# A second norm moved in among the output products, and the row of score maxima carried by a transfer

## The chip, the cores and the metric

The kernel runs on one core of one Trainium2 chip. The metric is the device time of one launch in microseconds; three runs of the kernel before gave 3368.09, 3373.2 and 3378.43 us, with a median of 3373.2 us.

## The reference, cut to what matters

Two layers work on 1152 tokens of width 1024: 128 context tokens and 1024 latent tokens, which share the weights and differ in their modulation. The parts of one layer that matter here:

```python
h = rms_norm(x, g1) * (1 + scale1) + shift1
# ... projections; attention in 12 heads (6 "gqa", 6 "mla"), softmax over the keys
out = jnp.concatenate([mla_out, fnet_out, gqa_out], axis=-1) @ w_out      # 1024 x 1024
x = x + gate1 * out
h = rms_norm(x, g2) * (1 + scale2) + shift2                               # the second norm
x = x + gate2 * ((silu(h @ w_gate) * (h @ w_up)) @ w_down)                # width 2816
```

All of it is in float32. The softmax subtracts the largest score of each query before the exponential.

## The kernel before, in words

Activations are kept transposed: `x` is 8 tiles of 128 features by 1152 tokens, and the tokens are cut into three thirds of 384 (`G = 3`, `GW = 384`). The first third holds the 128 context tokens and 256 latent ones, whose modulation differs, so an operation on it that uses the modulation takes two instructions (`halves`). A float32 product is made of three passes on fp32r parts (`mm3`, lines 1975 to 1977): each operand is split into a high part and the rest (`h_hi`, `h_lo`, `w_hi`, `w_lo`).

Every engine has its own program, written out by hand in order; semaphores alone tie them together. SyncE (SP) issues nearly all loads, ScalarE (ACT) the stores of what it evacuates, and GpSimd (POOL) splits the weights: each unit of 128x1024 takes a cast and a subtraction, after a wait for the load and for the slot, of which there are `RING = 6`. ScalarE and VectorE (DVE) share the evacuations.

**Attention.** The head loops are software-pipelined: while TensorE (PE) works on head y, it also makes scores of head y+1 with swapped operands (`max_scores`, line 2230), whose maxima per query VectorE reduces (`max_tile` and `max_join`, lines 1748 to 1756). This gives a column of 128 numbers for each of nine query tiles. `max_rows` (line 2319) turns each column, broadcast to 128 columns, by a transpose, so that every partition of PSUM holds the row of 1152 maxima. ScalarE copies 64 (gqa) or 32 (mla) partitions of it into the rows of `gb` or `mq_hi` (`max_row`, line 1355), where the score product subtracts it by way of a row of ones among the keys. Then TensorE does the second group of value products (`values`, line 2301, 12 matmuls) and starts `scores` of the next head, which waits for `row_done`. In ScalarE's order `max_row` stands behind the last exponential of the head (line 1311).

**Output products.** The 24 tiles (8 feature tiles by 3 thirds) follow `out_tile`: tiles 0 to 11 are features 0 to 3, third by third; tiles 12 to 23 are features 4 to 7, and each feature goes through all three thirds. Each tile is 24 matmuls into one of four banks. VectorE adds the gated tile into `x` (line 1878), ScalarE squares it (line 1100), VectorE sums the squares into `rs` (line 1895). After tiles 22 and 23 and at the end TensorE sums `rs` over the partitions by a product with ones (`square_sum`, line 2055), one for each third.

**Second norm.** Then `norm_x` (ScalarE) and `norm_split` (VectorE) go over 24 tiles in order of the thirds: root (lines 1078, 1079), three Newton steps (1510 to 1515), and for each tile a multiplication (1526, VectorE), the high part (1116, ScalarE) and the rest (1536, VectorE). The first feed-forward chunk starts with gate and up for one third after another; in its first half TensorE waits for each tile of the norm (`nx_done`) before the 6 matmuls that use it. The second half waits for the silu of ScalarE (line 1426), which itself comes only behind the whole norm. POOL waits for the whole norm before it splits units 4 and 5 of that chunk. In layer 0 the loads `f_buf` of the next layer's modulation weights come behind that in SP's order.

Of the kernel before, what the change touches and what calls it, by code (L numbers as in the profile page):

```python
# [13 lines left out]
P = 128  # L14
# [174 lines left out]
CONSTS = 8  # L189
# [22 lines left out]
def out_tile(n):  # L212

    return (n % OUT_FIRST, n // OUT_FIRST) if n < OUT_FIRST * G else divmod(n, G)
# [65 lines left out]
def build(nc, a, o):  # L280
    ctx = ExitStack()
    with ctx:
# [28 lines left out]
        mod_sel = place("mod_sel", [P, 2], F32, ring_at + (RING + 4) * 4096 + 3072)  # L311
        wk = keep("wk", [P, 4, GW])
# [131 lines left out]
        max_mm, max_done, row_tr, row_done = sem("max_mm"), sem("max_done"), sem("row_tr"), sem("row_done")  # L444
# [29 lines left out]
        g_fin_loaded, y_tr, y_sum, y_out_done = sem("g_fin_loaded"), sem("y_tr"), sem("y_sum"), sem("y_out_done")  # L474
# [472 lines left out]
        def _(pool):  # L947
# [5 lines left out]
            for l in range(DEPTH):  # L953
                def wait_slot_used(u):
# [67 lines left out]

                pool.wait_ge(late_ev, LATE_HERE)
# [32 lines left out]
        def _(act):  # L1056
# [25 lines left out]
            def norm_x(l, stat0, n0, which, out0=0):  # L1082

                if which == 1:

                    act.wait_ge(mix_split, out0 + G * DK)
                for i in range(G * DK):
                    if which == 1:

                        k, g = out_tile(i)  # L1090
                        act.wait_ge(out_add, out0 + i + 1)
                    else:
                        g, k = divmod(i, DK)
                        if l:
                            act.wait_ge(down_add, (l * CHUNKS - 1) * G * DK + 6 + i + 1)
                        else:
                            act.wait_ge(x_ev_dve, 3 * (g + 1))
                            act.wait_ge(x_ev_act, 3 * (g + 1))
# [3 lines left out]
                def root_x(g):  # L1102
                    if which:
                        act.wait_ge(sq_mm, G * l + g + 1)
                    else:
                        act.wait_ge(sq_used, n0 + 4 + (g + 1) * DK)
                    root(stat0 + g, sum_bank(n0, g), D_MODEL)

                root_x(0)
                if which == 0:  # L1110
                    act.wait_ge(lay_ready, l + 1)
                for i in range(G * DK):
                    g, k = divmod(i, DK)
                    act.wait_ge(nx_mul, n0 + i + 1)
                    for c, c0, c1 in halves(g):
                        ins = nc.scalar.activation(h_hi[:, k, c0:c1], wk[:, i % 4, c0 - g * GW:c1 - g * GW],
                                                   ACT.Identity, bias=lmod[:, 24 * which + k, c:c + 1])
                    ins.then_inc(nx_hi, 1)
                    if k == DK - 4 and g + 1 < G:
                        root_x(g + 1)  # L1120

            for l in range(DEPTH):

                norm_x(l, l * STATS, l * (2 * G * DK), 0)
# [265 lines left out]
                max_row(l * NHEADS, False)  # L1390
# [24 lines left out]
                norm_x(l, l * STATS + STATS - G, l * (2 * G * DK) + G * DK, 1, l * (G * DK))  # L1415
# [13 lines left out]
            for i in range(9):  # L1429

                act.wait_ge(y_tr, i + 1)
# [14 lines left out]
        def _(dve):  # L1446
# [70 lines left out]

            def norm_split(stat0, n0, which):

                def mul(i):  # L1520
                    g, k = divmod(i, DK)
                    if k == 0:
                        newton(stat0 + g, g)
                        dve.wait_ge(stat_rs, stat0 + g + 1)
                    for c, c0, c1 in halves(g):
                        ins = nc.vector.scalar_tensor_tensor(  # L1526
                            out=wk[:, i % 4, c0 - g * GW:c1 - g * GW], in0=x[:, k, c0:c1],
                            scalar=gs[:, which, k, c:c + 1], in1=rs[:, g, c0 - g * GW:c1 - g * GW],
                            op0=ALU.mult, op1=ALU.mult)
                    ins.then_inc(nx_mul, 1)  # L1530

                def low(i):
                    g, k = divmod(i, DK)
                    dve.wait_ge(nx_hi, n0 + i + 1)
                    for c, c0, c1 in halves(g):
                        ins = nc.vector.scalar_tensor_tensor(  # L1536
                            out=h_lo[:, k, c0:c1], in0=wk[:, i % 4, c0 - g * GW:c1 - g * GW],
                            scalar=lmod[:, 24 * which + k, c:c + 1], in1=h_hi[:, k, c0:c1].bitcast(F32),
                            op0=ALU.add, op1=ALU.subtract)
                    ins.then_inc(nx_done, 1)  # L1540

# [1039 lines left out]
```

## Time and profile before

| what | value |
|---|---|
| median of three runs | 3373.2 us (3368.09 to 3378.43) |
| profiled execution | 3374.94 us, span 3373.1 us, mean granted TensorE clock 0.979 |
| TensorE busy | 3236.0 us (96%) |
| VectorE busy | 1904.8 us (56%) |
| ScalarE busy | 762.5 us (23%) |
| GpSimd busy | 797.9 us (24%) |
| share of the chain that ended last | PE 86%, DVE 8%, DMA 2%, issue 1%, ACT 1% |

The first six rows say how long and how busy; busy counts an instruction from start to end, and matmuls overlap, so 96% is not 96% of what TensorE could do. The last row follows the work that ended last back from its end: what stands there is what the time is made of. The 1.84 us between the span and the profiled execution's time lie around the program.

### The profile page before, as it was taken

What the parts mean: (1) busy time and instruction counts of PE and PEld (TensorE: products, weight loads), DVE (VectorE), ACT (ScalarE), POOL (GpSimd) and SP (SyncE); (2) the same over time, 40 slices, a digit from 0 to 9 for tenths busy, and PEclk for the clock granted to TensorE, in tenths of its full rate; (3) what the DMA queues carried; (4) which work ended last, traced back from release to release, by engine and by line L of the source; (5) the groups of instructions that cost most, each with busy time, mean ns of one, the idle gap of its engine ahead of it and who ended that gap; (6) DMA issues with size and microseconds to landing.
All of it is one profiled execution on the core that took longest, in us unless ns stands there. A gap on an engine that the chain in (4) does not pass through costs nothing.

```text
span 3373.1 us, 48238 instructions
## 1 busy us (share of the span) xinstructions
PE 3236.0 (96%) x17630; PEld 2845.3 (84%) x17630; DVE 1904.8 (56%) x3353; ACT 762.5 (23%) x1178; POOL 797.9 (24%) x430
## 2 busy tenths in 40 slices
PE   7998999989799999999999989999889999999998
PEld 5997555569799999999989875555789999999997
DVE  7546776763755555555565477777455333444334
ACT  4323454431300000000032234554221000000001
POOL 1312211222222232222113112222123322322220
PEclk8998999999999999999999999999899999999999
DMA  6445544231122222222114444221211111111101
GB/s 204 140 130 155 145 125 138 83 88 58 58 68 62 62 68 75 68 67 67 55 36 154 141 150 107 62 59 31 85 47 51 44 44 37 47 40 37 50 25 56
DMA packets 306459, 271.35 MB, mean 80 GB/s; under 512 B 65826, under 2 KB 268538, under 8 KB 306346
## 3 DMA queue, kind: packets, MB, share of 16 engines
q1 hardware_dynamic: 277494, 234.38, 23.9%
q10 hardware_dynamic: 28852, 35.49, 3.0%
q8 instruction: 69, 1.13, 0.1%
q14 instruction: 44, 0.36, 0.0%
HBM read 221.91 MB, written 48.02 MB: 80 GB/s over the span
## 4 chain that ended last, share of the span: by engine, by line
PE 86%; DVE 8%; DMA 2%; issue 1%; ACT 1%; SPq 0%; POOL 0%; ACTq 0%; DVEq 0%; POOLq 0%
PE ps L1975 23%; PE ps L1977 23%; PE ps L1976 23%; PE ps L2301 6%; PE ps L2230 4%; PE ps L2280 1%; DVE h_lo L1536 1%; DVE wk L1526 1%; PE ps L2281 1%; PE ps L2065 1%; PE ps L2319 1%; DVE ada_acc L1475 1%; DVE part_max L1750 1%; PE ps L2310 1%; PE ps L2016 1%
## 5 line engine op out<-in xcount | busy, mean ns | idle before, releaser
L1975 PE MATMUL ps<-h_hi,w_hi 128*128 128x384 f32 (+1 forms) x3120 | 1066.6, 342 | 46.9 <-DVE h_lo L1536 31.2
L1976 PE MATMUL ps<-h_lo,w_hi 128*128 128x384 f32 (+1 forms) x3120 | 1055.3, 338 | 0.0
L1977 PE MATMUL ps<-h_hi,w_lo 128*128 128x384 f32 (+1 forms) x3120 | 1054.8, 338 | 0.0
L1975 PEld LDWEIGHTS ps<-h_hi,w_hi 128*128 128x128 f32 (+1 forms) x3120 | 588.0, 188 | 62.4 <-DVE h_lo L1536 23.8
L1976 PEld LDWEIGHTS ps<-h_lo,w_hi 128*128 128x128 f32 (+1 forms) x3120 | 588.1, 188 | 6.6
L1977 PEld LDWEIGHTS ps<-h_hi,w_lo 128*128 128x128 f32 (+1 forms) x3120 | 587.6, 188 | 3.2
L1878 DVE SCALAR_TENSOR_TENSOR x<-ps,lmod,x 128x384 f32<-128x384 f32 (+2 forms) x768 | 369.9, 513 | 282.7 <-PE ps L1977 282.6
L1934 DVE TENSOR_TENSOR wk<-ps,wk 128x384 f32<-128x384 f32 x132 | 73.6, 557 | 670.4 <-PE ps L1977 666.1
L1426 ACT ACTIVATE wk<-ps 128x384 f32<-128x384 f32 x132 | 64.7, 492 | 1481.2 <-PE ps L1977 1462.1
L1048 POOL CAST w_hi<-w_stage 128x1024 fp32r<-128x1024 f32 x120 | 125.0, 1042 | 1056.3 <-PE ps L1977 877.4
L1975 PE MATMUL ps<-act_hi,w_hi 128*128 128x384 f32 x1056 | 358.5, 339 | 0.0
L1977 PE MATMUL ps<-act_hi,w_lo 128*128 128x384 f32 x1056 | 356.2, 337 | 0.0
L1976 PE MATMUL ps<-act_lo,w_hi 128*128 128x384 f32 x1056 | 355.1, 336 | 0.0
L1750 DVE TENSOR_REDUCE part_max<-ps 128x1 f32<-128x384 f32 x576 | 283.4, 551 | 83.9 <-PE ps L2230 83.3
L1050 POOL TENSOR_TENSOR w_lo<-w_stage,w_hi 128x1024 fp32r<-128x1024 f32 x120 | 288.3, 2403 | 9.6
L978 POOL CAST w_hi<-w_stage 128x1024 fp32r<-128x1024 f32 (+3 forms) x64 | 72.8, 1138 | 705.8 <-DVE h_lo L1536 194.1
L1311 ACT ACTIVATE p_main<-ps 128x1024 f32<-128x1024 f32 x180 | 184.4, 1024 | 192.7 <-PE ps L1977 129.3
L980 POOL TENSOR_TENSOR w_lo<-w_stage,w_hi 128x1024 fp32r<-128x1024 f32 (+3 forms) x72 | 172.5, 2397 | 131.6 <-DVE w_hi L1590 126.5
L1976 PEld LDWEIGHTS ps<-act_lo,w_hi 128*128 128x128 f32 x1056 | 198.8, 188 | 0.0
L1977 PEld LDWEIGHTS ps<-act_hi,w_lo 128*128 128x128 f32 x1056 | 198.6, 188 | 0.0
L1975 PEld LDWEIGHTS ps<-act_hi,w_hi 128*128 128x128 f32 x1056 | 198.3, 188 | 0.0
L1769 DVE TENSOR_TENSOR p_acc<-p_acc,p_main 128x1024 f32<-128x1024 f32 x132 | 167.2, 1267 | 13.6 <-ACT p_main L1311 4.5
(289 smaller groups left out, 3849.0 us busy)
## 6 DMA issues: line engine op xcount, KB each, us to landing
w_stage<-in_w_ffn_gate SPq DMA_DIRECT2D x44, 512.0 KB, 3.7
w_stage<-in_w_ffn_up SPq DMA_DIRECT2D x44, 512.0 KB, 3.7
w_stage<-in_w_ffn_down SPq DMA_DIRECT2D x44, 512.0 KB, 3.2
f_buf<-in_w_ada SPq DMA_DIRECT2D x176, 128.0 KB, 2.1
ada_buf<-in_w_ada SPq DMA_DIRECT2D x36, 512.0 KB, 6.0
s_in<-ev_p ACTq DMA_DIRECT2D x66, 192.0 KB, 2.6
w_stage<-in_w_in SPq DMA_DIRECT2D x24, 512.0 KB, 4.0
ada_w<-in_w_ada SPq DMA_DIRECT2D x4, 2048.0 KB, 17.8
```

The lines of the kernel that those rows point to most:

```text
L980: pool.tensor_tensor(w_lo[:, s, 0:w], w_in_st[:, st, 0:w], w_hi[:, s, 0:w].bitcast(F32), ALU.subtract).then_inc(unit_split, 1)
L1048: pool.tensor_copy(w_hi[:, s, :], w_in_st[:, st, :]).then_inc(unit_hi, 1)
L1050: pool.tensor_tensor(w_lo[:, s, :], w_in_st[:, st, :], w_hi[:, s, :].bitcast(F32), ALU.subtract).then_inc(unit_split, 1)
L1311: nc.scalar.activation(p_pair(half, i), s_pair(i), ACT.Exp).then_inc(exp_done, 1)
L1750: nc.vector.tensor_reduce(part_max[:, t, j:j + 1], ps[:, MAX_BANK + j, 0:MAX_W], AX_X, ALU.max)\
L1769: nc.vector.tensor_tensor(p_acc[:, half, :], one, p_pair(half, i), ALU.add).then_inc(sum_add, 1)
L1878: ins = nc.vector.scalar_tensor_tensor(out=x[:, m, c0:c1], in0=ps[:, bank, c0 - g * GW:c1 - g * GW], scalar=lmod[:, gate + m, c:c + 1], in ...
L1975: nc.tensor.matmul(out, wh, xh, start=first, stop=False)
L1976: nc.tensor.matmul(out, wh, xl, start=False, stop=False)
L1977: return nc.tensor.matmul(out, wl, xh, start=False, stop=last)
L2230: nc.tensor.matmul(ps[:, MAX_BANK + j, 0:MAX_W], q[:, qs], k[:, CTX + MAX_W * j:CTX + MAX_W * (j + 1)], start=True, stop=True)\
L2301: nc.tensor.matmul(ps[VD * j:VD * (j + 1), OUT_BANK, :], v[:, i, 0:VD], p_pair(half, i)[:, 512 * j:512 * (j + 1)], start=(i == 1), stop=(i ...
```

## The change

Two things change, in both layers.

1. The row of maxima: `neg_max` keeps the context tile in column 0 and the other tiles behind it. One transpose turns its nine columns into nine partitions of 128 numbers. ScalarE copies these to `row_tiles` in SBUF, waits for its own copy, and issues a transfer from the nine partitions to the one row of `gb` or `mq_hi`. `scores` waits for the transfer. The rows under it in `gb` are cleared once per layer by VectorE.
2. The output products: features 4 to 7 go third by third as well, so the first third is done after tile 15, the second after tile 19. `square_sum` of the first third stands behind tile 17, that of the second behind tile 21, that of the last in the first feed-forward chunk, between its first and second third. The norm of tiles 0 to 8 (the first third and one tile of the second) is placed among tiles 18 to 22 on VectorE and ScalarE; the other 15 follow the last product. Squares use two of the four `wk` buffers, the norm the other two. POOL's slots of features 4 to 7 come free only after the last product.

```diff
 def out_tile(n):
-    return (n % OUT_FIRST, n // OUT_FIRST) if n < OUT_FIRST * G else divmod(n, G)
+    part, i = divmod(n, OUT_FIRST * G)
+    return OUT_FIRST * part + i % OUT_FIRST, i // OUT_FIRST
+ROOT_AT = (17, 21)
+NORM_AT = {18: (0,), 19: (1, 2), 20: (3, 4), 21: (5, 6), 22: (7, 8)}
+NORMED, NORM_ROOT = 9, 14
...
                     else:
-                        pool.wait_ge(out_mm, l * G * DK + max(G * (u - U_OUT + 1), OUT_FIRST * G))
+                        pool.wait_ge(out_mm, l * G * DK + (OUT_FIRST * G if u < U_OUT + OUT_FIRST else G * DK))
...
+            def norm2(l, stat0, n0):
...
+                for i in range(G * DK):
+                    square(i)
+                    for j in NORM_AT.get(i, ()):
+                        norm_high(n0, j, 1, 2 + j % 2)
+                    if i in ROOT_AT:
+                        root_x(ROOT_AT.index(i))
+                for j in range(NORMED, G * DK):
+                    if j == NORM_ROOT:
+                        root_x(2)
+                    norm_high(n0, j, 1, 2 + j % 2)
...
-                def max_row(y, mla):
+                def max_row(y, mla, first=False):
+                    act.wait_ge(row_tr, y + 1)
+                    if not first:
+                        act.wait_ge(row_done, 16 * y)
+                    nc.scalar.activation(row_tiles[:, :], ps[0:MAX_TILES + 1, MAX_BANK, 0:P], ACT.Copy).then_inc(row_out, 1)
+                    act.wait_ge(row_out, y + 1)
                     if mla:
                         act.wait_ge(q_low, y + 1)
-                    act.wait_ge(row_tr, y + 1)
+                    else:
+                        act.wait_ge(att_const, l * CONSTS + 3)
                     r0, dst = (96, mq_hi) if mla else (64, gb)
-                    nc.scalar.activation(dst[r0:P, :], ps_flat[r0:P, max_at:max_at + T], ACT.Copy).then_inc(row_done, 1)
+                    act.dma_start(dst[r0:r0 + 1, :].bitcast(F32), row_tiles[:, :].bitcast(F32)).then_inc(row_done, 16)
...
+                nc.vector.memset(gb[64:P, :].bitcast(F32), 0.0).then_inc(att_const, 1)
...
                 for n in range(G * DK):
                     m, g = out_tile(n)
                     dve.wait_ge(out_mm, l * G * DK + n + 1)
                     add_gated(m, g, 16, n % 4, out_add)
...
                     if n >= 1:
                         add_square(n - 1)
+                    for j in NORM_AT.get(n, ()):
+                        if j >= 2:
+                            dve.wait_ge(nx_done, n0 + j - 1)
+                        norm_mul(stat0, n0, 1, j, 2 + j % 2)
+                        if j:
+                            norm_low(n0, 1, j - 1, 2 + (j - 1) % 2)
                 add_square(G * DK - 1)
-                norm_split(l * STATS + STATS - G, l * (2 * G * DK) + G * DK, 1)
+                for j in range(NORMED, G * DK):
+                    dve.wait_ge(nx_done, n0 + j - 1)
+                    norm_mul(stat0, n0, 1, j, 2 + j % 2)
+                    norm_low(n0, 1, j - 1, 2 + (j - 1) % 2)
+                norm_low(n0, 1, G * DK - 1, 2 + (G * DK - 1) % 2)
...
-                        pe.wait_ge(row_done, y + 1)
+                        pe.wait_ge(row_done, 16 * y + 16)
...
-                    for t in range(MAX_TILES + 1):
-                        c0 = max_at + (0 if t == MAX_TILES else CTX + t * P)
-                        ins = nc.tensor.transpose(ps_flat[:, c0:c0 + P], neg_max[:, t:t + 1].to_broadcast([P, P]),
-                                                  ident[:, :])
-                    ins.then_inc(row_tr, 1)
+                    nc.tensor.transpose(ps[0:MAX_TILES + 1, MAX_BANK, 0:P], neg_max[:, 0:MAX_TILES + 1], ident[:, :])\
+                        .then_inc(row_tr, 1)
...
-                    if G * DK - 2 <= n < G * DK + 1:
-                        square_sum(norm2, n - G * DK + 2, n, rs)
+                    if n in ROOT_AT:
+                        square_sum(norm2, ROOT_AT.index(n), 4 * ROOT_AT.index(n) + 16, rs)
...
                             if first and t == 0:
+                                pe.wait_ge(out_add, l * G * DK + min(G * DK, G * DK - 2 + 2 * g))
+                                if g == 1:
+                                    square_sum(norm2, 2, G * DK, rs)
                                 for k in range(DK):
                                     pe.wait_ge(nx_done, norm2 + g * DK + k + 1)
```

`norm_mul`, `norm_high` and `norm_low` are the bodies of lines 1526, 1116 and 1536 of before, with the buffer given by the caller. The end of the kernel uses one semaphore fewer for its transposes, which moves nothing.

## Rows read from the trace of the kernel before

**Rows 1.** The page's fourth part: the chain that ended last, by engine.
```profile
PE 86%; DVE 8%; DMA 2%; issue 1%; ACT 1%; SPq 0%; POOL 0%; ACTq 0%; DVEq 0%; POOLq 0%
```
**Rows 2.** Timeline of one head change, layer 1: start, duration (us), engine, line, operation.
```profile
2169.77 1.02 ACT L1311 ACTIVATE p_main<-ps 128x1024 f32<-128x1024 f32 x1 [0.45 <-PE ps L2281]
2170.09 1.20 PE L2319 MATMUL ps<-ident,neg_max 128*128 128x128 f32 x9 [0.51 <-DVE neg_max L1756]
2171.21 1.94 PE L2301 MATMUL ps<-p_main,gv 128*64 128x512 f32 x8
2171.38 1.13 ACT L1355 ACTIVATE mq_hi<-ps 32x1152 fp32r<-32x1152 f32 x1 [0.59 <-PE ps L2319]
...
2173.94 0.33 PE L1975 MATMUL ps<-mq_hi,mk_hi 128*128 128x128 f32 x1
2174.53 0.28 ACT L1300 ACTIVATE p_c<-ps 128x128 f32<-128x128 f32 x1 [2.02 <-PE ps L1977]
```
**Rows 3.** DMA issues of the whole run: queue, count, KB each, median us to landing.
```profile
s_kn<-ev_q ACTq DMA_DIRECT2D x24, 160.0 KB, 3.3
s_qr<-ev_p ACTq DMA_DIRECT2D x6, 48.0 KB, 1.6
s_kr<-rope_x ACTq DMA_DIRECT2D x2, 16.0 KB, 1.9
cache_in<-in_cache_mla_krope SPq DMA_DIRECT2D x2, 16.0 KB, 2.5
kst_m<-s_kr SPq DMA_DIRECT2D x12, 160.0 KB, 5.1
```
**Rows 4.** Timeline of layer 1's first head.
```profile
2029.99 1.14 PE L2319 MATMUL ps<-ident,neg_max 128*128 128x128 f32 x9
...
2030.67 0.33 ACTq L1134 DMA_DIRECT2D s_kn<-ev_q  x1
...
2032.44 0.30 PE L2280 MATMUL ps<-ga,ka 128*128 128x128 f32 x1 [1.31 <-ACT gb L1355]
```
**Rows 5.** PE's timeline at the end of layer 1's output products.
```profile
2500.38 0.88 PE L2055 MATMUL ps<-rs,ones 128*128 128x384 f32 x2 [1.27 <-DVE rs L1895]
2501.44 0.34 PE L1977 MATMUL ps<-h_hi,w_lo 128*128 128x384 f32 x1
...
2505.08 0.34 PE L1977 MATMUL ps<-h_hi,w_lo 128*128 128x384 f32 x1
```
**Rows 6.** Chain of waits behind it: start, us, what, until the second half of gate and up.
```profile
2505.46 0.63 DVE x L1878
...
2510.18 0.57 DVE rs L1515
2510.78 0.76 DVE wk L1526 x2
...
2540.63 0.54 DVE wk L1526
...
2541.84 0.63 DVE h_lo L1536
...
2544.71 0.42 PE ps L1975
```
**Rows 7.** The same chain in layer 0.
```profile
850.53 0.19 PE ps L1977
...
887.13 0.63 DVE h_lo L1536
887.94 1.04 POOL w_hi L978
```
**Rows 8.** Timeline among layer 1's output products: GpSimd's weight split beside VectorE.
```profile
2458.20 0.55 DVE L1895 TENSOR_TENSOR rs<-rs,wk 128x384 f32<-128x384 f32 x1
...
2462.08 2.40 POOL L980 TENSOR_TENSOR w_lo<-w_stage,w_hi 128x1024 fp32r<-128x1024 f32 x1
2462.24 2.65 DVE L1895 TENSOR_TENSOR rs<-rs,wk 128x384 f32<-128x384 f32 x1
```

More of the change, by code:

```diff
@@ L188 @@
 MAX_STEPS = MAX_TILES * MAX_PIECES + 1
-CONSTS = 8
+CONSTS = 9
 K_ORDER = [3, 4, 5, 6, 7, 0, 1, 2]
@@ L1021, in _ @@
                 lows_mla(l * NHEADS + NHEADS - 1)
+                pool.wait_ge(row_done, 16 * (l + 1) * NHEADS)
                 pool.wait_ge(late_ev, LATE_HERE)
@@ L1112, in norm_x @@
                 for i in range(G * DK):
[L1113 to L1120, printed above, removed]
+                    norm_high(n0, i, 0, i % 4)
@@ new lines, in norm1, with norm_high @@
+                    if i % DK == DK - 4 and i // DK + 1 < G:
+                        root_x(i // DK + 1)
+            def norm_high(n0, i, which, slot):
+                g, k = divmod(i, DK)
+                act.wait_ge(nx_mul, n0 + i + 1)
+                for c, c0, c1 in halves(g):
+                    ins = nc.scalar.activation(h_hi[:, k, c0:c1], wk[:, slot, c0 - g * GW:c1 - g * GW], ACT.Identity,
+                                               bias=lmod[:, 24 * which + k, c:c + 1])
+                ins.then_inc(nx_hi, 1)
@@ new lines, in norm2, with square, root_x @@
+            def norm2(l, stat0, n0):
+                act.wait_ge(mix_split, (l + 1) * G * DK)
+                def square(i):
+                    k, g = out_tile(i)
+                    act.wait_ge(out_add, l * G * DK + i + 1)
+                    act.wait_ge(sq_used, n0 + i + 3)
+                    nc.scalar.activation(wk[:, i % 2, :], x[:, k, cols(g)], ACT.Square).then_inc(sq_done, 1)
+                def root_x(g):
+                    act.wait_ge(sq_mm, G * l + g + 1)
+                    root(stat0 + g, sum_bank(n0, g), D_MODEL)
+                for i in range(G * DK):
[8 more added lines that the diff above has]
+                    norm_high(n0, j, 1, 2 + j % 2)
@@ new lines, in norm_mul @@
+            def norm_mul(stat0, n0, which, i, slot):
+                g, k = divmod(i, DK)
+                if k == 0:
+                    newton(stat0 + g, g)
+                    dve.wait_ge(stat_rs, stat0 + g + 1)
+                for c, c0, c1 in halves(g):
+                    ins = nc.vector.scalar_tensor_tensor(
+                        out=wk[:, slot, c0 - g * GW:c1 - g * GW], in0=x[:, k, c0:c1],
+                        scalar=gs[:, which, k, c:c + 1], in1=rs[:, g, c0 - g * GW:c1 - g * GW],
+                        op0=ALU.mult, op1=ALU.mult)
+                ins.then_inc(nx_mul, 1)
@@ new lines, in norm_low @@
+            def norm_low(n0, which, i, slot):
+                g, k = divmod(i, DK)
+                dve.wait_ge(nx_hi, n0 + i + 1)
+                for c, c0, c1 in halves(g):
+                    ins = nc.vector.scalar_tensor_tensor(
+                        out=h_lo[:, k, c0:c1], in0=wk[:, slot, c0 - g * GW:c1 - g * GW],
+                        scalar=lmod[:, 24 * which + k, c:c + 1], in1=h_hi[:, k, c0:c1].bitcast(F32),
+                        op0=ALU.add, op1=ALU.subtract)
+                ins.then_inc(nx_done, 1)
@@ L2425, in _ @@
                 norm2 = l * (2 * G * DK) + G * DK
-                for n in range(G * DK + 1):
+                for n in range(G * DK):
                     if n < G * DK:
```

86 lines of the change are left out of this document (29 added, 57 removed).

## The prediction

> **What bounds the kernel now.** I read the chain of waits first: 86% of what ended last is TensorE, 8% VectorE [rows 1]. So a change is worth what it takes out of TensorE's stream, or out of the stretches where that stream stands still. Then I read the timelines of the two stretches that the change touches.
>
> At a head change [rows 2] nine transposes begin at 2170.09, the value products follow at 2171.21 and the next head's first score at 2173.94, as soon as they are through. ScalarE's copy of the row ends at 2172.51, 1.43 us before that. The transposes thus stand on the path with their whole length, and the row doesn't.
>
> At the end of the output products [rows 5, 6] the last matmul ends at 2505.42 (I call this T). From there the chain is VectorE's and ScalarE's: the last tile's addition, the root, Newton, and then 24 tiles of norm. The norm ends at 2542.47 = T + 37.05, the second half of gate and up starts at 2544.71 = T + 39.3, 2.24 us behind the norm. TensorE's own work in between is three thirds of 48 matmuls. 21 matmuls take 3.64 us [rows 5], 0.1733 each, so that is 25.0 us: over 14 us are standing still. Layer 0 has the same picture: from 850.72 to 887.76, 37.04 us, and GpSimd's split, which its chain goes on with, starts right behind [rows 7].
>
> **The row of maxima.** Nine transposes fill 1.12 us (2170.09 to 2171.21), 0.124 each; eight fewer give 1.00 us, and the score could start at 2172.94. Now the row must be there by then. ScalarE is busy with the exponential until 2170.79; its copy is then 128 columns instead of 1152, for which the nearest row is the exponential of 128 columns at 0.28 us [rows 2]. A hand-over costs 0.09 us (transposes' end at 2171.29 to the copy at 2171.38); I take it once for ScalarE's wait on its own copy and once for TensorE's on the transfer. The issue is at 2171.16 and the score at 2171.25 plus the transfer's time D, or at 2172.94 if that is later. No row shows a transfer from SBUF to SBUF, nor one of 4.5 KB with its landing. The nearest are ScalarE's small stores, 1.6 and 1.9 us, and a small load, 2.5 us [rows 3]. With 1.6 the row hides and the whole 1.00 us is won; with 1.9 the score is at 2173.15 and 0.79 is won; with 2.5, 0.19; at 2.69 nothing is left. I take 1.9, the smallest store in the rows (16 KB, on the same queue). There are 11 head changes in each of two layers: 22 x 0.79 = 17.4 us, with ends at 22.0 and 4.2.
>
> The Trainium skill ("DMA: Bandwidth & Descriptors", section "Anatomy of one DMA — SWDGE (gpsimd) path") gives a transfer a fixed cost of about 2.0 us, most of it the write's receipt, for another queue than ScalarE's. By that estimate 0.69 us is won per change and 15.2 in all; no run so far shows which it is.
>
> The first head of a layer has no value products to cover the transfer. Now 2.45 us pass from the transposes to the score [rows 4]. ScalarE issues its last store at 2030.67; copy and hand-over make the issue 2031.04, the score with D = 1.9 comes at 2033.03, 0.6 later than 2032.44. Should the row land only behind that store, whose like take 3.3 us [rows 3], it is 1.6 later. Between the two I take 1.0: 2 x 1.0 = 2.0 us lost. Behind it on ScalarE's queue there are only the next exponentials, which need that score anyway. VectorE's clearing of `gb` falls before its casts of the first gqa tiles, where it waits for their load; I count nothing, or 1 us a layer if that cover is gone. GpSimd's new wait for `row_done` is met heads earlier. Sum of this half: 17.4 - 2.0 = 15.4 us won.
>
> **The norm among the products.** TensorE: the wait of 1.27 us in front of tile 23 goes [rows 5], since the sums that are asked for behind tiles 17 and 21 were made a tile before; one more `square_sum` stands before the end instead, 0.7 us (2500.38 to tile 23's first pass at 2501.09, two passes ahead of its third at 2501.44). T moves up by some 0.5 us.
>
> VectorE, tiles 18 to 22: gated addition 0.63 [rows 6], sum of squares 0.55 [rows 8], two multiplications and two rests of the first third at about 0.70 each (0.76 for the first, of two instructions [rows 6]), 4.0 us against TensorE's 24 x 0.1733 = 4.16 a tile. That just fits, and four banks let VectorE be late without stopping TensorE. Tile 22 also has the second third's Newton steps, 3 x 0.57 = 1.7 us [rows 6], and VectorE comes to T about 1.3 us late. ScalarE has a square and two high parts in such a tile, less than VectorE.
>
> So at T the first third is normed and the feed-forward starts at once. What is late next is the other 15 tiles. GpSimd's splits of units 2 and 3, which stood among the products, now start at T (their slots wait for all 24 tiles): two times 1.04 and 2.40 [rows 7, 8], 7.4 us with the hand-overs. Beside such a subtraction VectorE's sum of squares took 2.65 us instead of 0.55 [rows 8]: it ends 0.4 us behind GpSimd's instruction. The norm's multiplications and rests have two operands in SBUF as that sum has, but none of them ran beside GpSimd in this trace, so I bound this from both sides.
>
> Blocked each time: until T + 7.4 VectorE gets through one operation for each of GpSimd's four instructions, namely two sums of squares, tile 9's multiplication and, at T + 8.3, tile 8's rest. Tiles 10 to 23 follow at 2 x 0.53 = 1.06 [rows 6], 14.8, with Newton 1.7, 0.3 behind the last root and 0.7 for the last tile's high part and rest: the norm ends at T + 26.0. TensorE needs tile 8 at T + 9.0 (48 matmuls, then the `square_sum`) and from there one tile each 1.04 us, so it waits only some 1.5 us in front of the Newton steps. The second half starts 2.24 behind the norm, at T + 28.2 instead of T + 39.3: 11.1, with the 0.5 above 11.6 us a layer.
>
> Not blocked: the norm ends at T + 22.4 and TensorE's own 25.0 + 0.7 bounds it; 39.3 - 25.7 + 0.5 = 14.1 us a layer.
>
> The Trainium skill ("SBUF — State Buffer", section "SBUF: two separate sides") has the shared port pair of VectorE and GpSimd as an exclusive lock for a whole instruction, for any VectorE operation with two SBUF inputs against a GpSimd one that reads SBUF. This speaks for the first end; the sum of squares bears it out with its 2.65 us, the norm's own instructions are untested here.
>
> I take the first end, by the nearest row: 2 x 11.6 = 23.2 us. If VectorE does not keep up in tiles 18 to 22 either, each microsecond of lag at T costs one at the end; I put the low end at 9 a layer. Layer 0's chain goes on from the norm's end through GpSimd's next splits and the loads behind them, so it moves by the same 11.6. The weights of features 6 and 7 are wanted 4 and 6 tiles sooner than now, at tiles 14 and 15; GpSimd starts on them when tile 11 is done and needs 3.7 us each, against 8.3 and 12.5 us until they are used. Nothing.
>
> **Sum.** 15.4 + 23.2 = 38.6 us. Against the profiled execution (span 3373.1, with what lies around it 3374.94) that is 3336.3; this execution is 1.7 us above the median of 3373.2. From the median: 3334.6, say 3335 us.
>
> **Rivals.**
> - *The transfer is as long as the transposes were.* It takes some 2.7 us, a little more than the small load's 2.5 [rows 3]. For it: nothing covers the transfer but 1.8 us of value products (2171.16 to 2172.94). Against: ScalarE's own stores are quicker. The head changes then give nothing and the first heads lose 2.7 - 1.3 = 1.4 each (0.6 at 1.9): 3373.2 - 23.2 + 2.8 = 3353. Chance 0.15.
> - *Everything hides.* D = 1.6 and no blocking by GpSimd: 22.0 - 1 + 28.2 = 49 us, 3324. For it: GpSimd is at work in only 7 of the 26 us from T to the norm's end. Chance 0.12.
> - *Slower.* The row waits behind other traffic as the head loads do (160 KB: 5.1 us [rows 3]). From D = 2.69 on each head change loses; the norm's gain is eaten where 22 (D - 2.69) + 2 (D - 1.3) = 23.2, at D = 3.5. At 5.1 it is 53 + 8 lost, less 23.2: 3373.2 + 38 = 3411. For it: both go through the same transfer engines. Against it: the row is 4.5 KB, and the quick rows of the same queue are larger than that. Chance 0.04.
> - *The norm gains nothing*, because the second half hangs on the whole norm and VectorE with its tiles among the products is as late as before: 3373.2 - 15.4 = 3358. VectorE's 4.0 of 4.16 us a tile speaks for some of this, the 14 us of idle TensorE against it. Chance 0.04.
>
> **Numbers.** Forecast 0.65, with its own range 3326 to 3345. The range takes in the first rival and most of the second: 3320 to 3354. What a measurement can tell from no change is about 0.3%, 10 us. The forecast and every rival but the slower one are faster by more; if the first and the last came together, nothing would be left (3376), for which I take 0.04 from their chances: faster 0.92, same 0.04, slower 0.04.
>
> **What would show it.** At a head change: one transpose, value products at once, the score 2.9 to 3.1 us behind the transpose instead of 3.85, and TensorE released by a DMA if D is over 1.7. At T: gate and up start within 0.5 us; the sum of squares and tile 9's multiplication last 1 to 2.6 us beside GpSimd; the second half starts near T + 28. The prediction is wrong if the score waits over 2.7 us for its row, if tiles 18 to 22 run at more than 4.3 us each, or if the norm ends later than T + 30.

## The result, and the profile after

| | before | after |
|---|---|---|
| median, 7 executions each | 3375.88 us (3368.09 to 3380.3) | 3352.53 us (3341.02 to 3358.8) |
| ratio, 95% interval | | 0.9927 [0.9912, 0.9942] |
| the same, 8 and 5 executions on another chip | 3376.15 us | 3349.49 us, 0.9917 [0.9903, 0.9931] |
| profiled execution | 3374.94 us, span 3373.1 | 3343.15 us, span 3341.3 |

The kernel is faster by 0.7 to 0.8%: the medians differ by 23.4 us in the first comparison and by 26.7 in the second. The forecast was 38.6: the direction and both mechanisms came, 12 to 15 us of the size did not. The forecast's own range, 3326 to 3345 us, misses the median; only the range that takes in the first rival, up to 3354, holds it. The profiled execution of after lies near the low end of its seven; with 31.8 us less it shows more of the gain than the median does. A candidate for that difference is described under "the first casts"; that it is the cause is not shown.

The chain that ended last looks as in [rows 1]: TensorE bounds the kernel as before, with one more percent each for DMA and "issue".

```profile
PE 86%; DVE 8%; DMA 3%; issue 2%; ACT 1%; SPq 0%; POOL 0%; ACTq 0%; DVEq 0%; POOLq 0%
```

**Head changes.** Timeline of after, the change to an mla head that [rows 2] showed (start, duration, engine, line, operation):

```profile
2150.75 0.28 PE L2365 MATMUL ps<-ident,neg_max 128*9 128x128 f32 x1 [0.51 <-DVE neg_max L1792]
2150.96 1.94 PE L2349 MATMUL ps<-p_main,gv 128*64 128x512 f32 x8
2151.35 0.25 ACT L1382 ACTIVATE row_tiles<-ps 9x128 fp32r<-9x128 f32 x1
2151.63 0.72 ACTq L1389 DMA_DIRECT2D mq_hi<-row_tiles  x1
...
2153.68 0.33 PE L2023 MATMUL ps<-mq_hi,mk_hi 128*128 128x128 f32 x1
```

The score comes 2.93 us behind the transpose, 3.85 before: 0.92 won, and no wait in front of it, so the row was there when the value products ended. All 11 other changes to an mla head show 2.93 or 2.94. The next change, to a gqa head, is another matter:

```profile
2180.75 0.28 PE L2365 MATMUL ps<-ident,neg_max 128*9 128x128 f32 x1
2180.96 2.79 PE L2349 MATMUL ps<-p_main,mv 128*64 128x512 f32 x12
2181.08 1.03 ACT L1339 ACTIVATE p_last<-ps 128x1024 f32<-128x1024 f32 x1 [1.30 <-PE ps L2025]
2182.00 0.25 ACT L1382 ACTIVATE row_tiles<-ps 9x128 fp32r<-9x128 f32 x1
2182.28 0.75 ACTq L1389 DMA_DIRECT2D gb<-row_tiles  x1
2184.31 0.32 PE L2328 MATMUL ps<-ga,ka 128*128 128x128 f32 x1 [0.56 <-DMA gb<-row_tiles]
...
2186.22 1.22 DVE L1805 TENSOR_TENSOR p_acc<-p_acc,p_last 128x1024 f32<-128x1024 f32 x1
2186.28 3.67 POOL L1002 TENSOR_TENSOR mq_lo<-qst_m,mq_hi 128x1152 fp32r<-128x1152 f32 x1 [23.62 <-ACT mq_hi L1369]
```

Here the last exponential starts behind the transpose, not ahead of it, so the copy comes 1.25 us behind the transpose instead of 0.60, and the issue 1.53 behind it. The score follows the issue by 2.03 us, and TensorE waits 0.56 for the DMA. The ten changes of this kind have the score 3.42 to 3.67 behind the transpose, 0.30 won on average.

The first head of a layer, to compare with [rows 4]: 3.52 us from the transpose to the score instead of 2.45, and 3.24 of it TensorE stands still.

```profile
2012.44 0.27 PE L2365 MATMUL ps<-ident,neg_max 128*9 128x128 f32 x1
...
2013.85 0.82 ACTq L1389 DMA_DIRECT2D gb<-row_tiles  x1
...
2015.96 0.45 PE L2328 MATMUL ps<-ga,ka 128*128 128x128 f32 x1 [3.24 <-DMA gb<-row_tiles]
```

**The norm.** The products now end at 2481.49 (T, layer 1). The chain of waits from there, for [rows 6]:

```profile
2482.11 3.74 DVE h_lo L1570 x2
...
2486.38 0.80 DVE rs L1933
2487.26 2.57 DVE rs L1933
...
2490.36 0.54 DVE h_lo L1570
...
2509.39 0.63 DVE h_lo L1570
...
2512.27 0.41 PE ps L2023
```

The norm ends at 2510.01 = T + 28.5, the second half of gate and up starts at T + 30.8, where it was T + 39.3. Layer 0 has the same numbers to 0.01 (T = 845.84, norm end 874.37, second half 876.63). GpSimd's two subtractions lie under the long instructions of VectorE (timeline; the second line is the two sums of squares):

```profile
2483.17 2.40 POOL L988 TENSOR_TENSOR w_lo<-w_stage,w_hi 128x1024 fp32r<-128x1024 f32 x1
...
2486.30 3.53 DVE L1933 TENSOR_TENSOR rs<-rs,wk 128x384 f32<-128x384 f32 x2
2486.83 2.59 POOL L988 TENSOR_TENSOR w_lo<-w_stage,w_hi 128x1024 fp32r<-128x1024 f32 x1
```

Taken one by one, a single VectorE instruction with two operands in SBUF gets through beside each of GpSimd's four (two casts, two subtractions): the two halves of tile 7's rest in 1.12 and 2.69 us, the two sums of squares in 0.86 and 2.57. Tile 9's multiplication and tile 8's rest, which the prediction had put there, run behind them at 0.60 each; tile 8's rest starts at T + 8.8 (2490.29 in the timeline).

### The profile page after: what moved, and what is told of

Read it like the earlier page. It is cut to its first block, busy times and chain, and to the rows that moved or that the text cites. A ratio compares the mean times of both kernels' runs of the same rounds, so it can differ in the third digit from the quotient of the medians.

```text
span 3341.3 us, 47923 instructions
## 1 busy us (share of the span) xinstructions
PE 3215.3 (96%) x17438; PEld 2824.6 (85%) x17438; DVE 1926.4 (58%) x3355; ACT 739.6 (22%) x1178; POOL 811.8 (24%) x430
## 4 chain that ended last, share of the span: by engine, by line
PE 86%; DVE 8%; DMA 3%; issue 2%; ACT 1%; SPq 0%; POOL 0%; ACTq 0%; DVEq 0%; POOLq 0%
PE ps L2023 24%; PE ps L2025 23%; PE ps L2024 23%; PE ps L2349 5%; PE ps L2278 4%; PE ps L2328 2%; DVE h_lo L1570 1%; PE ps L2329 1%; DVE wk L1559 1%; PE ps L2113 1%; DVE ada_acc L1509 1%; DMA gb<-row_tiles 1%; PE ps L2358 1%; DVE part_max L1786 1%; PE ps L2064 1%
## 5 line engine op out<-in xcount | busy, mean ns | idle before, releaser
L1805 DVE TENSOR_TENSOR p_acc<-p_acc,p_main 128x1024 f32<-128x1024 f32 x132 | 180.1, 1364 | 9.0 <-issue 2.0
```

The source lines that it names most:

```text
L1805: nc.vector.tensor_tensor(p_acc[:, half, :], one, p_pair(half, i), ALU.add).then_inc(sum_add, 1)
```

## The experiments

### One half alone

`e1_row_only` is the kernel before with the row of maxima changed and nothing else, `e2_norm_only` the kernel before with the product order and the norm changed and nothing else. Each takes its hunks of the diff as they are.

Expected of the first:

> The kernel before with only the row of maxima changed. Theory, from the trace of the whole change: the score starts 0.92 us sooner in the 12 changes to an mla head, 0.31 sooner in the 10 changes to a gqa head (the row's copy waits there for the last exponential, and the score for the transfer), and 1.05 later in the two first heads: 11.0 + 3.1 - 2.1 = 12.0 us won, ratio to the kernel before 0.9964. Rival: the sum on record, 15.4 us, ratio 0.9954. Second rival: the longer stand-still of TensorE in front of the first heads costs granted clock in many executions, so that the median gains under 8 us though the head changes are as said (ratio over 0.9976, with granted clocks under those of the kernel before).

Measured: 3369.55 us against 3379.38, ratio 0.9965 [0.995, 0.9979]: 11.8 us by the ratio, 9.8 by the medians. The score is 2.93 us behind the transpose in all 12 changes to mla, 3.42 to 3.68 in the ten to gqa, 3.51 and 3.52 in the first heads, as in the whole change. The interval holds 12.0 and 15.4 both; what decides between them are the distances in the trace. The second rival, over 0.9976, is left at the edge of the interval; the granted clock of the profiled execution was in fact lower, 0.976 against 0.979, but this execution also had the long wait at the first casts (below) in both layers.

Expected of the second:

> The kernel before with only the order of the output products and the second norm changed. Theory: the second half of gate and up starts at T + 30.8 as in the whole change, in both layers, instead of T + 39.3, and the products end 0.6 us sooner: 18.5 us won, ratio 0.9945. Rival: the sum on record, T + 28.2 and 23.2 us, ratio 0.9931; then something of the row's half (its transfers, its semaphore in front of GpSimd's splits) would have slowed the norm in the whole change.

Measured: 3359.66 us, ratio 0.994 [0.9923, 0.9957]: 20.3 us by the ratio, 19.7 by the medians. The norm ends at T + 28.5 and the second half starts at T + 30.8 in both layers, the same as with the row changed: the row takes nothing from the norm. By the interval alone 23.2 us would do too; T + 28.2 is refuted by the trace.

### The row ahead of the last exponential

```diff
                         for i in range(4, STEPS):
+                            if i == STEPS - 1 and half and more:
+                                max_row(y + 1, False)
                             exp_pair(y, half, i, opens)
-                        if more:
-                            max_row(y + 1, half == 0)
+                        if more and not half:
+                            max_row(y + 1, True)
```

> The whole change, with ScalarE's copy and issue of the row ahead of the last exponential in the changes to a gqa head. Theory (the issue is late there because ScalarE is in that exponential, which ends 1.3 us behind the transpose; the transfer itself takes 2.0 us): the copy starts 0.4 us behind the transpose instead of 1.1 to 1.25, the score 2.93 behind it instead of 3.42 to 3.67, and TensorE waits for no row but those of the first heads: 10 x 0.62 = 6.2 us less than the whole change. Rival (the transfer into gb is slow by itself, or takes longer the earlier it starts, as it shares the queues with the head loads): the score stays over 3.3 us behind the transpose and nothing is won. Second rival (the exponential that is now 1.3 us late is missed by the next head's value products): the score moves up but a wait on the exponential takes its place, 0 to 3 us won.

Measured: 3352.59 us, ratio 0.9928 [0.991, 0.9946]: as the whole change, 0.9927. Yet the score is 2.93 us behind the transpose in all 22 changes; the rival of the slow transfer has fallen. The timeline shows where it is given back (start, duration, engine, line, operation, as in all timelines here):

```profile
2193.54 1.02 ACT L1339 ACTIVATE p_last<-ps 128x1024 f32<-128x1024 f32 x1 [1.05 <-DVE p_acc L1807]
2194.76 0.33 PE L2330 MATMUL ps<-ga,ka 128*128 128x128 f32 x1
...
2196.75 3.03 POOL L1002 TENSOR_TENSOR mq_lo<-qst_m,mq_hi 128x1152 fp32r<-128x1152 f32 x1 [23.00 <-ACT mq_hi L1369]
2197.30 3.56 DVE L1807 TENSOR_TENSOR p_acc<-p_acc,p_last 128x1024 f32<-128x1024 f32 x1
...
2201.58 0.90 PE L2280 MATMUL ps<-mk_hi,mq_hi 128*128 128x384 f32 x2 [0.69 <-DVE part_max L1788]
```

Since the score is earlier, GpSimd's subtraction for the next mla head starts earlier too, and now ahead of VectorE's last addition by 0.55 us. In the whole change the addition was ahead, by 0.06 (2186.22 and 2186.28). Whoever is ahead runs almost undisturbed, and the other pays: there the addition took 1.22 and GpSimd 3.67, here GpSimd 3.03 and the addition 3.56. The reductions of the maxima queue behind the addition on VectorE, and TensorE waits 0.69 us for them.

This change is the worst of ten. The addition is long (3.48 to 3.57 us) in all of them, but TensorE waits for the maxima in six only, 0.32 to 0.69 us, and five of these are in layer 1. From the first head's transpose to the last head's, layer 0 takes 325.89 us, 2.3 less than in the whole change, and layer 1 306.53, 2.1 more: together nothing. My second rival had the right shape (a wait takes the place of the gain) with the wrong wait.

So the next kernel holds GpSimd back instead:

```diff
-                def lows_mla(y):
+                def lows_mla(y, adds=0):
 
                     pool.wait_ge(q_high, y + 1)
+                    if adds:
+                        pool.wait_ge(sum_add, adds * ADDS)
                     settle(pool)
...
-                with pool.Fori(0, HEADS - 1) as p:
-                    lows_mla(l * NHEADS + 2 * p + 1)
+                for p in range(HEADS - 1):
+                    lows_mla(l * NHEADS + 2 * p + 1, l * NHEADS + 2 * p)
                     lows_gqa(l * NHEADS + 2 * p + 2)
-                lows_mla(l * NHEADS + NHEADS - 1)
+                lows_mla(l * NHEADS + NHEADS - 1, l * NHEADS + NHEADS - 2)
```

> The kernel with the row ahead of the last exponential, and GpSimd's subtraction for the next mla head held back until VectorE has added the last exponential of the head before. Theory (in the kernel with the row first, GpSimd's subtraction began 0.55 us ahead of that addition, which then took 3.56 us instead of 1.22 and made the maxima late, so TensorE waited 0.7 us for them and gave back what the earlier score had won): the addition is back at 1.2 us, TensorE does not wait for the second group of max scores, and the 10 changes to a gqa head keep their 0.62 us each: 6.2 us less than the whole change. Rival (the later exponential alone makes the addition late, GpSimd or not): the wait of 0.7 us stays, and nothing is won.

Its timeline at the same change:

```profile
2199.01 1.23 DVE L1809 TENSOR_TENSOR p_acc<-p_acc,p_last 128x1024 f32<-128x1024 f32 x1
...
2200.41 2.67 POOL L1004 TENSOR_TENSOR mq_lo<-qst_m,mq_hi 128x1152 fp32r<-128x1152 f32 x1 [24.95 <-ACT mk_hi L1377]
```

The addition is back at 1.23, TensorE's wait for the second group is gone in all ten changes, and the score stays at 2.93. From this change's transpose to the next head's TensorE takes 24.71 us, where the row first alone took 25.86 and the whole change 25.38. From the first head's transpose to the last head's the layers take 325.23 and 301.77 us, 2.97 and 2.69 less than in the whole change (328.20 and 304.46; the six profiles with its head changes lie between 327.2 and 328.2, and 303.8 and 305.3); five times 0.62 is 3.1. The median, 3351.84 us with ratio 0.9922 [0.9898, 0.9947], does not show it: this kernel's profile has the long wait at the first casts (below) in both layers, the profile of the whole change in neither.

### Four buffers, and the splits held back

```diff
+def norm_slot(j):
+
+    return 2 + j % 2 if j < NORMED else j % 4
...
+                dve.wait_ge(sq_used, n0 + G * DK + 4)
                 for j in range(NORMED, G * DK):
-                    dve.wait_ge(nx_done, n0 + j - 1)
-                    norm_mul(stat0, n0, 1, j, 2 + j % 2)
-                    norm_low(n0, 1, j - 1, 2 + (j - 1) % 2)
+                    if j == NORMED + 1:
+                        dve.wait_ge(nx_done, n0 + NORMED)
+                    norm_mul(stat0, n0, 1, j, norm_slot(j))
+                    norm_low(n0, 1, j - 1, norm_slot(j - 1))
...
```

> The whole change, with four buffers instead of two for tiles 9 to 23 of the second norm, so that VectorE no longer waits for its own last rest before each multiplication. Theory: the tile behind T goes from 1.185 to 1.06 us, 13 tiles x 0.12 = 1.6 us a layer; the norm ends at T + 26.9 instead of T + 28.5, the second half starts at T + 29.2 instead of T + 30.8: 3.2 us less than the whole change. Rival (the pace of 1.185 is ScalarE's, which makes the high part and hands it over between the two): the pace and T + 28.5 stay.

VectorE's timeline in the whole change, two multiplications in a row, 1.18 us apart:

```profile
2492.11 0.62 DVE L1559 SCALAR_TENSOR_TENSOR wk<-x,gs,rs 128x384 f32<-128x384 f32 x1
...
2493.29 0.62 DVE L1559 SCALAR_TENSOR_TENSOR wk<-x,gs,rs 128x384 f32<-128x384 f32 x1
```

The same with four buffers, 1.06 us apart, and the last rest (T is 2491.49):

```profile
2505.30 0.61 DVE L1564 SCALAR_TENSOR_TENSOR wk<-x,gs,rs 128x384 f32<-128x384 f32 x1
...
2506.36 0.61 DVE L1564 SCALAR_TENSOR_TENSOR wk<-x,gs,rs 128x384 f32<-128x384 f32 x1
...
2517.91 0.62 DVE L1575 SCALAR_TENSOR_TENSOR h_lo<-wk,lmod,h_hi 128x384 fp32r<-128x384 f32 x1 [0.15 <-ACT h_hi L1124]
```

A tile takes 1.06 us instead of 1.18, the norm ends at T + 27.0, the second half starts at T + 29.3 in both layers: 1.5 us a layer. Median 3348.29 us, ratio 0.9908 [0.9892, 0.9924], on the chip on which the row first had 0.9928; the time agrees with 3 us won but would not show them alone.

The other suspect is GpSimd:

```diff
-                for u in range(U_OUT + STAGES, U_FFN + 4):
+                for u in range(U_OUT + STAGES, U_FFN + 2):
                     split_unit(u)
                 pool.wait_ge(nx_done, (l + 1) * (2 * G * DK))
-                for u in range(U_FFN + 4, U_FFN + 6):
+                for u in range(U_FFN + 2, U_FFN + 6):
```

> The whole change, with GpSimd's splits of units 2 and 3 of the first feed-forward chunk held back until the second norm has ended. Theory (the two subtractions hold up VectorE's instructions with two operands in SBUF, the rest of tile 7 with 3.74 us and the sums of squares with 3.53): all of VectorE's instructions behind T last 0.6 us or less, the rest of tile 8 starts at T + 3.3 instead of T + 8.8, the norm ends at T + 23.0 instead of T + 28.5; the second half then waits for these splits and starts at T + 30 to 31 as before, so that the time does not move. Rival (the long instructions wait for something else, the sums on TensorE or ScalarE's squares): they stay, and the norm ends at T + 28.5 and the second half at T + 36.

VectorE around T (2478.38):

```profile
2479.00 0.74 DVE L1570 SCALAR_TENSOR_TENSOR h_lo<-wk,lmod,h_hi 128x128 fp32r<-128x128 f32 x2
...
2480.19 1.23 DVE L1933 TENSOR_TENSOR rs<-rs,wk 128x384 f32<-128x384 f32 x2
```

The 3.74 and 3.53 us have become 0.74 and 1.23. The rest of tile 8 starts at T + 3.5, the norm ends at T + 23.2 instead of T + 28.5, and the second half, which now waits for the splits, starts at T + 30.7. GpSimd's splits thus cost the norm 5.3 us, and letting them come later wins nothing: one execution, 3342.23 us, beside 3343.15 of the whole change's profiled execution. TensorE has finished its own work at T + 25.6 in this kernel and then waits 5.1 us for the splits, so an order in which neither the splits nor the norm keep it waiting could still win something; none was tried.

### The first heads by the old way

```diff
-                def max_rows(y):
+                def max_rows(y, first=False):
 
                     pe.wait_ge(max_done, (y + 1) * MAX_STEPS)
+                    if first:
+                        for t in range(MAX_TILES + 1):
+                            c0 = max_at + t * P
+                            ins = nc.tensor.transpose(ps_flat[:, c0:c0 + P], neg_max[:, t:t + 1].to_broadcast([P, P]),
+                                                      ident[:, :])
+                        ins.then_inc(row_tr, 1)
+                        return
...
```

with ScalarE's copy of the whole row into `gb` for that head.

> The whole change, with the nine transposes and the copy of the whole row, as before the change, for the first head of each layer alone. Theory: its first score is 2.45 us behind the transposes' start as before the change instead of 3.51, so 1.06 x 2 = 2.1 us are won, and TensorE stands still for 1.3 us instead of 3.2 in front of it, after which the granted clock is at half for 6.8 us as before instead of 10.2. Rival: the clock falls for as long as with the transfer.

Timeline of layer 1's first head:

```profile
2016.86 1.14 PE L2372 MATMUL ps<-ident,neg_max 128*128 128x128 f32 x9
...
2019.36 0.30 PE L2332 MATMUL ps<-ga,ka 128*128 128x128 f32 x1 [1.36 <-ACT gb L1382]
```

2.50 us in both layers instead of 3.51, so 1.0 each. The granted clock was at half for 6.8 us there in both layers (10.2 in the whole change, and in 14 of the 16 layers with the transfer). That shorter stretch wins nothing that shows: from the first score to the next head's transpose TensorE takes 24.48 us on the mean of the 16 layers with the transfer and 24.45 on that of the eight whose first head has none. One execution, 3345.89 us, tells nothing of 2 us.

### The first casts

In front of the first max scores of a layer VectorE casts `ga` and `ka`, and the change put the clearing of `gb` ahead of that. Timeline of the kernel with four buffers, layer 1, as an example of what most kernels with the clearing show:

```profile
1994.19 1.02 DVE L1855 MEMSET gb<- 64x1152 f32 x1 [0.19 <-issue]
1995.24 0.76 DVE L1780 CAST ga<-qst_g 128x1152 fp32r<-128x1152 f32 x1
1996.18 2.62 POOL L1021 TENSOR_TENSOR ga<-qst_g,ga 64x1152 fp32r<-64x1152 f32 x1 [29.86 <-DVE ga L1780]
1996.90 2.58 DVE L1782 CAST ka<-kst_g 128x1280 fp32r<-128x1280 f32 x1 [0.90 <-DMA kst_g<-s_gk]
...
1999.63 0.29 PE L2275 MATMUL ps<-ka,ga 64*128 64x128 f32 x1 [2.88 <-DVE ka L1782]
```

GpSimd starts as soon as `ga` is cast. When `kst_g` arrives after that, the cast of `ka` takes 2.58 us instead of 0.83, and ends 0.68 behind GpSimd. So the clearing, by moving the cast of `ga`, moves the end of GpSimd and with it everything. What follows is dearer. The granted clock is at half for a stretch (columns: window, us, PE busy with its instructions, granted clock, DMA share, GB/s; 0.50 is 1.2 of 2.4 GHz):

```profile
1999.60:2006.40 6.80, 6.77 (x24) 0.66 0.66 172
2006.40:2012.00 5.60, 5.60 (x16) 0.50 0.71 190
```

From the first max score to the transposes of the first head TensorE takes 18.6 us when the clock stays up. Over the profiles taken, two layers each:

| | wait before the first max score | to the transposes |
|---|---|---|
| before | 1.55, 1.55 | 18.61, 18.61 |
| norm alone | 1.54, 1.56 | 18.62, 21.58 |
| the eight profiles with the clearing ahead, 6 layers of 16 | 0.11 to 0.65 | 18.60 to 18.62 |
| the same eight, the other 10 layers | 2.72 to 3.02 | 21.56 to 24.55, mean 22.36 |

The layers with the long wait lose 1.2 + 3.8 = 5.0 us against before, the others win 1.3 by the wait alone, because there `kst_g` was in place and the cast of `ka` began up to 0.13 us ahead of GpSimd or together with it. The profiled execution of the whole change had two of the good ones. The mean over the 16 is 2.6 us lost a layer, 5.2 in an execution. Then the clearing was put behind the casts:

```diff
-                nc.vector.memset(gb[64:P, :].bitcast(F32), 0.0).then_inc(att_const, 1)
                 dve.wait_ge(att_const, l * CONSTS + 2)
                 first_highs()
+                nc.vector.memset(gb[64:P, :].bitcast(F32), 0.0).then_inc(att_const, 1)
```

> The whole change, with VectorE's clearing of the lower rows of gb behind its casts of the first gqa tiles instead of ahead of them. Theory (the clearing, 1.02 us, puts the cast of ga and with it GpSimd's subtraction 1.05 us later, which then holds up the cast of ka; TensorE stands still for 2.73 us in front of the first max scores in three kernels with the clearing, 1.55 without; only in the profiled execution of the whole change did TensorE come late enough to hide it): 1.55 us or less in both layers, and the granted clock does not fall there for 7 to 10 us: 1.2 us and up to 4 us of half clock a layer, 2.4 to 10 us in all against executions of the whole change near its median, nothing against its fastest. Rival (the wait is set by the load of kst_g alone): 2.7 us stay, and the time is that of the whole change.

The same place in that kernel:

```profile
1995.69 2.65 POOL L1016 TENSOR_TENSOR ga<-qst_g,ga 64x1152 fp32r<-64x1152 f32 x1 [26.41 <-DVE ga L1775]
1997.12 1.91 DVE L1777 CAST ka<-kst_g 128x1280 fp32r<-128x1280 f32 x1 [1.60 <-DMA kst_g<-s_gk]
...
1999.17 0.29 PE L2268 MATMUL ps<-ka,ga 64*128 64x128 f32 x1 [1.59 <-DVE ka L1777]
```

1.55 and 1.59 us of waiting, full clock behind it, 19.15 us to the transposes in both layers: 0.54 more than 18.61, since the clearing (1.02 us, from 1999.32) now stands in front of the first reductions. Median 3347.34 us (3345.49 to 3349.37), ratio 0.9915 [0.9893, 0.9936]. That is no measurable difference from the whole change's 0.9927 and 0.9917; the waits and the clock are shown, their worth in the median is worked out from ten layers and not shown.

> The whole change itself once more, beside the kernel below on one chip. Theory (whether TensorE waits 2.7 us in front of the first max scores, and how long the granted clock then stays at half, differs from one execution to the next): the executions spread again over 3341 to 3359 us, the median is 3352 plus or minus 4, and in this profile the wait is 2.7 us in at least one layer, where the profile of the whole change had 0.1 and 0.2 us. Rival (the spread is the chip's, whatever the kernel): it is no wider than that of the kernel before on the same chip.

The long wait was there in one layer, 2.73, and 0.24 in the other. But the spread, 5.7 us (3344.79 to 3350.5), was no wider than the kernel before's 6.2 beside it. So this run speaks for the rival: that the wait makes the wide spread of the first seven executions stays open.

### All of it together

> The whole change with all that the experiments point to: the row ahead of the last exponential in the changes to a gqa head with GpSimd's subtraction for the next mla head behind VectorE's last addition; four buffers for the norm behind T; the first heads by nine transposes; the clearing of gb behind the first casts, and GpSimd's first subtraction for gqa behind both of them. From the median of the whole change with the late clearing, 3347.3: 6.1 (row first) + 3.0 (buffers) + 2.0 (first heads) less, and 0 to 2 for the cast of ka that no longer waits for GpSimd: 3335 us, ratio to the kernel before 0.988. Rival (the gains stand at one place and are given back at a later one, as with the row first alone): not under 3342, no faster than four buffers and the late clearing would be together.

Measured: 3332.39 us (3331.64 to 3334.99) beside 3349.49 of the whole change and 3376.15 of before; ratio to before 0.9868 [0.9853, 0.9884] against 0.9917 [0.9903, 0.9931]. It beats both kernels; 43.8 us less than before. All 22 head changes have 2.93 to 2.97, the second half starts at T + 29.3, the first heads have 2.50. With GpSimd's first subtraction behind both casts, the cast of `ka` takes 0.83 in both layers. What TensorE still waits there, 0.58 us in layer 0 and 0.10 in layer 1, comes from the load of `kst_g`, for which the cast waits. Layer 1:

```profile
1987.81 0.83 DVE L1792 CAST ka<-kst_g 128x1280 fp32r<-128x1280 f32 x1 [1.24 <-DMA kst_g<-s_gk]
...
1988.78 0.29 PE L2285 MATMUL ps<-ka,ga 64*128 64x128 f32 x1
1988.81 2.64 POOL L1025 TENSOR_TENSOR ga<-qst_g,ga 64x1152 fp32r<-64x1152 f32 x1 [29.30 <-DVE ka L1792]
```

## Why the prediction was right, and where it was off

| term | forecast | measured |
|---|---|---|
| head changes | 22 x 0.79 = 17.4 | 12 x 0.92 + 10 x 0.30 = 14.1 |
| first heads | -2.0 | 2 x 1.06 = -2.1 |
| norm | 2 x 11.6 = 23.2 | 2 x (8.5 + 0.87) = 18.7 |
| clearing of `gb` | nothing, or 1 a layer | -5.2 on the mean of 16 layers, +2.8 in the profiled execution |
| sum | 38.6 | 30.7 before the last row, 25.5 with its mean |

The medians differ by 23.4 and 26.7 us. In the profiled execution the terms make 30.7 + 2.8 = 33.5 where 31.8 were measured.

- *The transfer's time was right.* D was taken as 1.9, so 1.99 from issue to score; where the score waits for it this is 2.02 to 2.15 in the profile of the whole change, and 2.00 to 2.19 over all profiles, but for one change (under the rivals). The Trainium skill's fixed cost of about 2.0 us ("DMA: Bandwidth & Descriptors", "Anatomy of one DMA — SWDGE (gpsimd) path") agrees, though it is stated for another queue. What was wrong is one step before: "the issue is at 2171.16" was read from a change to an mla head and used for all 22. In a change to a gqa head ScalarE is still in the last exponential. The rows for it were in the trace of before (timeline, layer 1):

```profile
2201.01 1.20 PE L2319 MATMUL ps<-ident,neg_max 128*128 128x128 f32 x9
2201.34 1.02 ACT L1311 ACTIVATE p_last<-ps 128x1024 f32<-128x1024 f32 x1 [1.30 <-PE ps L1977]
2202.39 1.12 ACT L1355 ACTIVATE gb<-ps 64x1152 fp32r<-64x1152 f32 x1
```

The score stood 3.85 us behind the transposes at both kinds of change, since this later copy still ended 1.35 us ahead of it; so the score alone did not show the difference. At the changes to an mla head the row was there in time, as it was not in the forecast, and 0.92 was won instead of 0.79. The full 1.00 is missed because the transpose that is left holds up the value products for 0.21 us and not for 0.124.

- *The first heads* came at the forecast number, 1.06 each against 1.0, and that is partly luck: 1.0 was the middle between two cases, and neither came. The forecast added copy and hand-over to the start of ScalarE's last store and left out the 0.33 us for which that issue holds the queue [rows 4]. So the issue came 1.35 to 1.41 us behind the transpose and not 1.05; the row did not queue behind the store.
- *T* moved up by 0.87: from the end of the twelfth tile to T it is 52.08 us before and 51.21 after; forecast 0.5. Tiles 18 to 23 take 4.16 us each, as worked out, with 0.65 more where a `square_sum` stands in front, and the wait in front of the last tile is gone.
- *Blocked each time* was the right end: one such VectorE instruction to each of GpSimd's four, the rest of tile 8 at T + 8.8, forecast T + 8.3, and the splits cost 5.3 us. Two of the four were not those forecast, the halves of tile 7's rest in place of tile 9's multiplication and tile 8's rest. The rule of the exclusive port pair (the Trainium skill, "SBUF — State Buffer", "SBUF: two separate sides") now holds for the norm's own instructions: 3.74 us beside the splits, 0.74 without them.
- *The mis-sized term of the norm* is the pace behind it. "Tiles 10 to 23 follow at 2 x 0.53 = 1.06" was the pace of the old norm with four buffers. With two, VectorE waits before each multiplication for its own rest of two tiles ago: 1.18 us, 1.5 a layer. Of the remaining 1.1 of the 2.6 us by which T + 28.2 was missed, 0.5 are the later start; the other 0.6 were not followed up.
- *The clearing* was priced by its own 1.02 us. Its price is the GpSimd instruction that it moves into the way of the next cast, and the clock behind the wait.
- *The rivals.* 3353 us, the first rival's time, is what the first median came to, by another way: the head changes gave 14.1 us and not nothing. That the whole range held the median is therefore luck. "Everything hides" fell with GpSimd, and the norm did gain. Of the row queueing behind other traffic little showed: in the second profile of the whole change one of the 12 changes to an mla head has its score 0.22 us late, for a reason that the profile does not name.

## What to carry to other kernels

Read a wait at every kind of place where it stands: two head changes that look alike in the code had ScalarE free at 0.6 and at 1.25 us behind the transpose, and one reading priced 22 changes. When an instruction is moved on VectorE or GpSimd, ask which instruction of the other it will now meet, since the one that starts second pays: 1.0 us for a subtraction of GpSimd 0.06 us behind, 2.3 us for an addition of VectorE 0.55 us behind. A semaphore that fixed the order cost nothing here, where GpSimd's result was wanted late. Count buffers when a loop is moved: the pace of a loop belongs to its buffers as much as to its instructions.

## What was not expected of the hardware

- ScalarE's queue is held 0.72 to 0.87 us by the issue of a 4.5 KB transfer from nine partitions to one row, where its stores of 160 KB take 0.33.
- A cast with one input (`ka`, 0.83 us alone) is held up by GpSimd's subtraction just as additions with two are: 2.52 to 3.30 us in the ten layers with the long wait.
- A wait of TensorE of 2.7 us in front of the first max scores was followed in all ten layers by a stretch at half clock that cost 3.0 to 5.9 us, more than the wait; after 1.55 us this happened in one of six layers.
